# VectorE takes U's low part of odd blocks in the gate-building stage, and the mixing loop loads its latent state up front

**Profiler page.** One profiled execution on the slowest core, in us unless ns is written; L12 is line 12 of the kernel. 1 busy time (PEld: TensorE's weight loads), 2 busy tenths in 40 slices (PEclk: granted clock), 3 DMA queues, 4 the chain that ended last, 5 costly groups with the idle time before them and its releaser, 6 DMA issues. The chain is left out here.

```text
span 3613.5 us, 50302 instructions
## 1 busy us (share of the span) xinstructions
PE 3330.6 (92%) x17854; PEld 2994.0 (83%) x17854; DVE 2813.8 (78%) x4693; ACT 1252.5 (35%) x2299; POOL 1653.7 (46%) x1014
## 2 busy tenths in 40 slices
PE   5989969599799999899999999999799999999997
PEld 2989959554799999899899999999688888888886
DVE  3555237497477799999787888886699999999998
ACT  2331135233322221222666666665222222222221
POOL 0000012111111477776777777776365556555550
PEclk8999979799899999999999999999899999999999
DMA  4235334452111477776788888888999999999994
GB/s 170 101 129 174 109 105 146 161 147 88 53 36 36 148 246 251 239 248 213 273 315 316 320 321 322 317 317 299 321 365 366 360 375 365 367 360 369 371 363 161
DMA packets 379005, 880.27 MB, mean 244 GB/s; under 512 B 32530, under 2 KB 198946, under 8 KB 375682
## 3 DMA queue, kind: packets, MB, share of 16 engines
q1 hardware_dynamic: 256004, 390.58, 33.0%
q0 software_dynamic: 115600, 423.31, 31.9%
q10 hardware_dynamic: 7280, 65.01, 4.7%
HBM read 740.61 MB, written 138.18 MB: 243 GB/s over the span
## 5 line engine op out<-in xcount | busy, mean ns | idle before, releaser
L1842 POOL DMA_INDIRECT hT<-peer_v,hT x372 | 547.2, 1471 | 444.7 <-DVE hrow L1863 329.4
L1702 PE MATMUL ps<-h_hi,u_hi 128*128 128x384 f32 x2048 | 701.7, 343 | 37.5 <-POOL u_lo L1591 29.8
L1702 PE MATMUL ps<-h_lo,u_hi 128*128 128x384 f32 x2048 | 691.1, 337 | 0.0
L1702 PE MATMUL ps<-h_hi,u_lo 128*128 128x384 f32 x2048 | 690.5, 337 | 0.0
L1965 PE MATMUL ps<-v_hi,a_hi 128*128 128x512 f32 x1536 | 598.7, 390 | 22.9 <-DVE ga_rest L1880 20.4
L1965 PE MATMUL ps<-v_hi,ga_rest 128*128 128x512 f32 x1536 | 598.3, 389 | 0.0
L1965 PE MATMUL ps<-vw_rest,a_hi 128*128 128x512 f32 x1536 | 598.3, 389 | 0.0
L1863 DVE SCALAR_TENSOR_TENSOR hrow<-hT,dots,hrow 128x1024 f32<-128x1024 f32 x372 | 457.3, 1285 | 0.0
L1591 POOL TENSOR_TENSOR u_lo<-uw,u_hi 128x1024 fp32r<-128x1024 f32 x126 | 334.0, 2651 | 202.4 <-ACT u_hi L1499 201.2
L1702 PEld LDWEIGHTS ps<-h_hi,u_hi 128*128 128x128 f32 x2048 | 390.7, 191 | 41.5 <-issue 38.7
L1587 POOL DMA_INDIRECT hT<-u_rows,hT x212 | 342.6, 1616 | 120.5 <-DVE dots L1612 71.0
(11 more groups left out here) (327 smaller groups left out, 5660.4 us busy)
## 6 DMA issues: line engine op xcount, KB each, us to landing
uw<-u_T SPq DMA_DIRECT2D x128, 512.0 KB, 4.2
vw<-peer_v SPq DMA_DIRECT2D x128, 512.0 KB, 9.0
s_d<-so SPq DMA_DIRECT2D x256, 192.0 KB
gates_d<-big ACTq DMA_DIRECT2D x24, 2048.0 KB, 9.7
gt<-gates_d SPq DMA_DIRECT2D x32, 1536.0 KB, 28.6
ga<-s_d SPq DMA_DIRECT2D x128, 384.0 KB, 9.7
wmr<-w_modT SPq DMA_DIRECT2D x32, 512.0 KB, 4.1
tok_d<-st SPq DMA_DIRECT2D x54, 216.0 KB, 4.1
```

Source lines behind the costliest of these rows:

```text
L1702: mm = pe.matmul(g.ps[4 + 2 * s + b][:, 0:HALF], u[s][:, k, :], h[:, k, b * HALF:(b + 1) * HALF], start=(k == 0 and i == 0), stop=(k == KD ...
L1842: pool.indirect_dma_start(rows[n % NU], None, g.v_rows, bass.IndirectOffsetOnAxis(ap=g.pick[m % GT][:, m // GT:m // GT + 1], axis=0)).then ...
```

**Timings so far.**

| what | value |
|---|---|
| time, median of 3 | 3614.45 us (3613.23 to 3616.29) |
| the profiled execution's own time, and its span | 3615.19 us, 3613.5 us |
| granted TensorE clock, mean | 0.966 |
| TensorE busy from 1800 to 2400 us, per 100 us | 92.21 to 95.71 us |
| VectorE busy, 1600 to 1700 and 1800 to 1900 us | 99.07 and 82.30 us |
| GpSimd busy, 1800 to 1900 us | 76.66 us |
| TensorE waits for `u_lo` of GpSimd, whole run | 29.8 us, 12 times, all before 1700 us |
| TensorE waits for ScalarE's scaled one-hots, 1700 to 1800 us | 7.8 us, 4 times |
| GpSimd subtraction (line 1591) | x126, mean 2651 ns, median 2416 ns |
| ScalarE scaling of one-hots (line 1551) | x768, mean 389 ns |
| a VectorE fp32 addition of 128x1024 on the chain that ended last (line 1896) | 1.24 us |
| DMA share, 1800 to 1900 us | 0.89, 324 GB/s |

**Reference program.**

```python
def chunk_scan(q, k, v, log_a, s0, include_diag):     # the mixer's scan, s0: context zeros, latent cached
    ...
    y_inter = jnp.einsum('bcihn,bchpn->bcihp', qc * jnp.exp(cum).astype(dt)[..., None], starts)
    return (y_intra + y_inter).reshape(b, t, h, p), final

def peer(h, wq, keys, u_tab, v_tab):
    ...
    idx = jnp.take_along_axis(cand_idx, pos, axis=-1)
    g = jax.nn.softmax(top, axis=-1).astype(h.dtype)
    ...
        act = jax.nn.gelu(jnp.einsum('tkd,td->tk', u_tab[ix], hx))
        return jnp.einsum('tk,tkd->td', gx * act, v_tab[ix])
```

**Patch.** In blocks 60 to 123 the subtraction for odd blocks goes to VectorE, behind the third one-hot group of each pair of blocks, with its own semaphore `u_lo_mid`; even ones stay on GpSimd. TensorE and the load of U wait on the semaphore that belongs to the block. The gathers before block 60 are spread up to block 58 instead of 55. In the mixing loop the latent state has buffers of its own (the retention part borrows `gained`) and is loaded behind the first tile; the load of the output weights `wo` waits until the first tile has landed.

```diff
@@ mix_tokens
+        sf_latent = sb("sflatent", [P, W_])
+        f_state = lambda n: sf_latent if n == 1 else sf[n % 2]
+        r_state = lambda n: sr_latent if n == 1 else sr[n % 2]
...
+        sr_latent = gained[0:HD].rearrange("p k (f d) -> p k f d", f=2)
...
             load(0)
+            sp.dma_start(sf_latent[:], g.ssd_fwd_T).then_inc(latent_in, 16)
+            sp.dma_start(sr_latent[:, :, 0, :], g.ret_fwd_T.rearrange("n (h d) -> n h d", h=HEADS)).then_inc(latent_in, 16)
...
-                    sp.wait_ge(states_out, 32)
-                    sp.dma_start(sf[1][:], g.ssd_fwd_T).then_inc(states_out, 16)
-                    sp.dma_start(sr[1][:, :, 0, :], g.ret_fwd_T.rearrange("n (h d) -> n h d", h=HEADS)).then_inc(states_out, 16)
...
+            act.wait_ge(loaded[0], 96)
             act.dma_start(wo[:], g.w_out.rearrange("(k p) n -> p k n", p=P)).then_inc(wo_in, 16)
...
                 if n == 1:
-                    dve.wait_ge(states_out, 64)
+                    dve.wait_ge(latent_in, 32)
+                if n == 2:
+                    dve.wait_ge(states_out, 32)
...
                 elif n == 1:
-                    pe.wait_ge(states_out, 64)
+                    pe.wait_ge(latent_in, 32)
@@ hidden_and_gates
                 if e < H1:
-                    turn = slots_between(U1, 6, H1 - 4, e)
+                    turn = slots_between(U1, 6, H1 - 1, e)
...
-                if e + 2 < NE:
+                if e + 2 < NE and (e % 2 == 0 or not H1 <= e + 2 < H2):
                     low(e + 2)
...
+            def low(e):
+                dve.wait_ge(u_hi_ready, e + 1)
+                dve.tensor_tensor(u_lo[e % 2][:], uw[e % 2][:], f(u_hi[e % 2][:]), ALU.subtract).then_inc(u_lo_mid, 1)
...
                 for i in range(THREE):
                     group(p * THREE + i)
+                    if i == 2:
+                        low(H1 + 2 * p + 1)
                     n = dots(n, many * (i + 1) // THREE - many * i // THREE)
...
-                        half(m * 4 + (H1 + k), k % 2, b)
+                        if k % 2 == 0:
+                            half(m * 4 + (H1 + k), 0, b, False, u_lo_ready, 0, m * 2 + (H1 + k // 2 + 1))
+                        else:
+                            half(m * 4 + (H1 + k), 1, b, False, u_lo_mid, 0, m * 2 + (k // 2 + 1))
```

More of the change, by code:

```diff
@@ L958, in mix_tokens @@
         g1, wo, gained = sb("g1", [P, D]), sb("wo", [P, KD, D]), sb("gained", [P, KD, P])
+        sr_latent = gained[0:HD].rearrange("p k (f d) -> p k f d", f=2)
         xn = gained[:].rearrange("p k c -> p (k c)")
-        gn_in, nw_in, wo_in, g1_in = sem("gnin"), sem("nwin"), sem("woin"), sem("g1in")
+        gn_in, nw_in, wo_in, g1_in, latent_in = sem("gnin"), sem("nwin"), sem("woin"), sem("g1in"), sem("latent")
         rs_ready, xn_ready, turned, tile_ready, last_root, last_ms = sem("rs"), sem("xn"), sem("turned"), sem("tile"), sem("lroot"), sem("lms")
@@ L1008, in _ @@
                     load_x(n + 1)
+            sp.wait_ge(states_out, 32)
             for s in range(2):
@@ L1017, in _ @@
                     pool.wait_ge(inter_done, n - 1)
-                pool.tensor_copy(sr[s][:, :, 1, :], h8(g.SBr[:, b, :])).then_inc(sr_copied, 1)
+                pool.tensor_copy(r_state(n)[:, :, 1, :], h8(g.SBr[:, b, :])).then_inc(sr_copied, 1)
                 pool.wait_ge(gates_ready, n + 1)
@@ L1087, in states @@
                 if n == 1:
-                    dve.wait_ge(states_out, 64)
+                    dve.wait_ge(latent_in, 32)
+                if n == 2:
+                    dve.wait_ge(states_out, 32)
                 if n:
                     dve.wait_ge(inter_done, n)
-                dve.tensor_tensor(h8(scaled[:]), h8(sf[s][:]), row8(g.CD, n, 0), ALU.mult)
-                link(dve.tensor_tensor(h8(scaledr[0:HD, :]), sr[s][:, :, 0, :], heads_bcast(g.CD[0:HD, NT, 0:8]), ALU.mult))
+                dve.tensor_tensor(h8(scaled[:]), h8(f_state(n)[:]), row8(g.CD, n, 0), ALU.mult)
+                link(dve.tensor_tensor(h8(scaledr[0:HD, :]), r_state(n)[:, :, 0, :], heads_bcast(g.CD[0:HD, NT, 0:8]), ALU.mult))
                 dve.tensor_tensor(sf[o][:], scaled[:], rec[s][:, 2 * W_:], ALU.add)
@@ L1192, in inter @@
                     c, cols = c_in[s][:, gr, :], slice(gr * 256, (gr + 1) * 256)
-                    pe.matmul(g.ps[0][:, cols], c, sf[s][:, cols], start=True, stop=True)
+                    pe.matmul(g.ps[0][:, cols], c, f_state(n)[:, cols], start=True, stop=True)
                     pe.matmul(g.ps[1][:, cols], c, g.SB[:, b, cols], start=True, stop=True)
@@ L1196, in inter @@
                     mm = pe.matmul(g.ps[2 + h // 4][:, (h % 4) * P:(h % 4 + 1) * P], qT[s][:, h, :],
-                                   sr[s][:, h].rearrange("p f d -> p (f d)"), start=True, stop=True)
+                                   r_state(n)[:, h].rearrange("p f d -> p (f d)"), start=True, stop=True)
                 mm.then_inc(inter_done, 1)
@@ L1459, in hidden_and_gates @@
         u_hi_ready, u_lo_ready, s_done, act_done = g.u_hi_ready, g.u_lo_ready, sem("s"), sem("act")
+        u_lo_mid = sem("ulomid")
         top_ready, exp_done, sel_ready, turned, sel_copied = sem("top"), sem("exp"), sem("sel"), sem("turned"), sem("selc")
@@ L1477, in store, with load, both @@
                 sp.dma_start(g.s_d[bass.ds(e, 1), :, b * HALF:(b + 1) * HALF].rearrange("o p t -> p (o t)"), so[b][:]).then_inc(so_stored[b], 16)
-            def load(e, s):
-                sp.wait_ge(u_lo_ready, e - 1)
+            def load(e, s, freed, many):
+                sp.wait_ge(freed, many)
                 sp.dma_start(uw[s][:], g.u_T[bass.ds(e, 1)].rearrange("o p k c -> p (o k) c")).then_inc(u_loaded[s], 16)
[L1482 to L1488, removed]
+            load(2, 0, u_lo_ready, 1)
+            load(3, 1, u_lo_ready, 2)
+            def both(j, s):
+                for b in range(2):
+                    store(j * 2 + s, b)
+            for j0, j1, base in ((0, H1 // 2 - 1, 3), (H2 // 2 - 1, NE // 2 - 2, 3 - PAIRS)):
+                if j0:
+                    with sp.Fori(H1 // 2 - 1, H2 // 2 - 1) as j:
+                        both(j, 0)
+                        load(j * 2 + 4, 0, u_lo_ready, j + (2 + H1 // 2))
+                        both(j, 1)
+                        load(j * 2 + 5, 1, u_lo_mid, j + (2 - H1 // 2))
+                with sp.Fori(j0, j1) as j:
+                    for s in range(2):
+                        both(j, s)
+                        load(j * 2 + (s + 4), s, u_lo_ready, j * 2 + (s + base))
             for e in range(NE - 4, NE):
@@ L1694, in _, with half @@
         def _(pe):
-            def half(e, s, b, first=False):
+            def half(e, s, b, first=False, split=u_lo_ready, base=0, many=None):
                 if b == 0:
-                    pe.wait_ge(u_lo_ready, e + 1)
+                    pe.wait_ge(split, e + (base + 1) if many is None else many)
                 if not first:
@@ L1704, in half, with hidden @@
                 mm.then_inc(s_done, 1)
-            def hidden(e, s, first=False):
-                half(e, s, 0, first)
+            def hidden(e, s, first=False, base=0):
+                half(e, s, 0, first, u_lo_ready, base)
                 half(e, s, 1, first)
@@ L1738, in _ @@
                             product(m * (2 * THREE) + (k // 2 * THREE + i), k // 2 * THREE + i)
-                        half(m * 4 + (H1 + k), k % 2, b)
+                        if k % 2 == 0:
+                            half(m * 4 + (H1 + k), 0, b, False, u_lo_ready, 0, m * 2 + (H1 + k // 2 + 1))
+                        else:
+                            half(m * 4 + (H1 + k), 1, b, False, u_lo_mid, 0, m * 2 + (k // 2 + 1))
             with pe.Fori(H2 // 2, NE // 2) as j:
-                hidden(j * 2, 0)
-                hidden(j * 2 + 1, 1)
+                hidden(j * 2, 0, False, -PAIRS)
+                hidden(j * 2 + 1, 1, False, -PAIRS)
 VO = GT * NSEL - V1
```

**Forecast.** TensorE, about 95% busy and waiting for scaled one-hots, was taken to bound the gate-building blocks. Gate stage 25 plus mixing loop's head 8 minus delayed selection 2 made 31 us less: 3583 us, range 3566 to 3602.

**Outcome.** Change in run time: -0.42%.

The changed kernel takes 3600.38 us (median of 5 runs, 3597.35 to 3605.51), the kernel before in the same comparison 3614.66 us: the ratio is 0.9958, 95% interval 0.9945 to 0.9971, so 14 to 15 us less. The profiled execution's span is 3596.6 us against 3613.5 us, at a granted clock of 0.967 against 0.966. The forecast was 31 us less.

What follows compares the result with a forecast made beforehand.

Steps and rivals of the forecast that it cites:

- late one-hots and late rows bound the stage, with 42 us to win from TensorE's waits: Gate-building blocks: TensorE idles for scaled one-hots, late because VectorE awaits gathered rows; about 42 us can be won.
- the gathers behind GpSimd's subtractions would start earlier, worth 25 us: Gate-building blocks: 32 subtractions of about 2.4 us leave GpSimd, gathers behind start earlier; 25 of 42 us expected back.
- VectorE's new subtraction stands in the shadow of ScalarE's scalings: Gate-building blocks: the subtraction, right behind a one-hot pair, is hidden by ScalarE's eight scalings of 0.39 us.
- The prediction's own way to slower: Gate-building blocks: in-order VectorE is the limit, TensorE waits 40 us more, less the head's 8: 3646 us; slower 0.06.
- VectorE's load hardly grows: Gate-building blocks: VectorE gains 40 us of subtractions, but one-hot pairs no longer beside GpSimd's subtraction save 2.2 us each.
- The mixing loop's head, 8 us: Mixing loop's start: latent-state wait goes, first-tile wait shrinks 6 us, perhaps 2 us return through late output weights; net 8.
- VectorE's wait of 4.58 us: Mixing loop's head: VectorE's 4.58 us wait for the latent state was to go.
- The 2 us for late output weights: Mixing loop's head: perhaps 2 us of the gain return because the output weights land late.
- VectorE sets the end of the blocks before the gate stage: Before the gate blocks: TensorE's 29.8 us wait for GpSimd may shrink, but VectorE, 99% busy, sets that end.
- the 2 us loss: Before the gate blocks: gathers spread three blocks later may delay the selection by 2 us.

**Why the prediction was right in direction and off in size.**

The main cause: in the gate-building stage the relief of GpSimd and the price on VectorE cancelled, because the relief shortened one stretch of the round that paces the stage and the subtraction lengthened another; what remained was the mixing loop's head. The direction came from the head alone; the stage, from which 25 of the 31 us were forecast, gave nothing. With the head's change alone the kernel took 3603.66 us against 3617.15 us; with everything, 3600.38 against 3614.66 us. Taken apart in the gate stage: 764.6 us with all subtractions on GpSimd, 737.2 us with the odd ones taken off GpSimd and VectorE's cut to 8 of 1024 columns, 762.3 us with VectorE doing them in full. So the relief gave 27.4 us and VectorE's work took 25.1 us of it. Each is the length of one profiled execution, and the same gate stage took 761.1 us in the kernel before, so they hold to a few us.

The same in VectorE's order, where each round of two blocks makes three groups of one-hots with the dot products of gathered rows between them. Averages of the first 31 rounds, in us, from the groups' starts in the timelines:

| kernel | first group to second | second to third | third to the next first | round |
|---|---|---|---|---|
| all subtractions on GpSimd | 6.07 | 11.36 | 6.28 | 23.71 |
| odd ones off GpSimd, 8 columns on VectorE | 5.18 | 11.71 | 5.98 | 22.87 |
| odd ones on VectorE in full (the change) | 5.44 | 11.44 | 6.87 | 23.74 |

The relief shows most behind the first group, whose rows had been gathered behind GpSimd's odd subtraction; the price shows behind the third group, where VectorE's subtraction stands.

Step by step:

- **That late one-hots and late rows bound the stage, with 42 us to win from TensorE's waits: right in the wait, too low in size.** With the four late gathers of each pair of blocks issued ahead of GpSimd's subtraction, VectorE's waits for rows (127.7 us in the changed kernel) and TensorE's for one-hots (37.9 us) were gone between 1800 and 2420 us, the stage fell from 762.3 to 711.2 us and the kernel took 3548.19 us, 0.9808 of the kernel before. That is 51 us: TensorE's waits in the stage fell from 43.5 to 5.4 us, and its busy time also fell, from 718.5 to 703.5 us, at a granted clock of 0.99 against 0.98.
- **That the gathers behind GpSimd's subtractions would start earlier, worth 25 us: near in size, 27.4 us, taken by itself.** The 25 us were chosen within the 42 and not worked out, so the nearness is in part luck. The forecast overlooked that the even subtraction, which waits for ScalarE, stays ahead of the row that VectorE uses before its third one-hot group. GpSimd waited 207.3 us for ScalarE's split in the changed kernel, against 97.3 us before.
- **That VectorE's new subtraction stands in the shadow of ScalarE's scalings: wrong, and this is the step that failed.** It was put at no cost, against the scaling of the group just made, and beside that scaling it does run (1844.98 to 1846.20 us, the scaling from 1843.96 to 1846.42, in one pair of blocks read from the trace). But behind it in VectorE's order everything else is late: three dot products and the next one-hots move back by 1.13 us (from 1844.98 to 1846.11 us), and on those hang ScalarE's next scaling, its split, GpSimd's subtraction, the gather, and VectorE's own next group, a loop of 23.70 us in that pair, where TensorE by itself needs an estimated 22.0 us per pair. Cut to a sliver, it gave back 25.1 us of the stage and about 31 us of the time; done twice, it cost 39 us more, 1.23 us per pair. The prediction's own way to slower, 32 delays of 1.24 us on an in-order VectorE, was near this price; it left out the relief that paid for it.
- **That VectorE's load hardly grows: right, and beside the point.** Its busy time is 2811.8 us against 2813.8 us, with 32 subtractions of 1.22 us more: the one-hots fell from a mean of 1572 to 1516 ns, the dot products on the one buffer from 1339 to 1245 ns. A pair of one-hots beside GpSimd's even subtraction still takes 4.56 us instead of 2.36. The Trainium skill's page "SBUF — State Buffer", in "Who interferes with whom", says that a VectorE instruction with two SBUF inputs contends with a GpSimd instruction that reads SBUF. The trace agrees: the one-hots, which read two SBUF tiles, take 2.2 us longer beside a GpSimd subtraction of 2.93 us.
- **The mixing loop's head, 8 us: mis-sized, 13 us.** TensorE's wait for the first tile fell from 21.84 to 13.60 us, 8.2 us instead of 6. From there to TensorE's first product of the latent tile it took 17.65 instead of 22.30 us, 4.65 us less, where the forecast had VectorE's wait of 4.58 us go; of that wait 1.91 us are left, now for the tile's own loads. The 2 us for late output weights never came: TensorE's first product with them waited 1.18 us, for ScalarE's copy, as before.

These two lines of the changed kernel's timeline show the waits that are left, 13.60 and 1.91 us (start us, us, instruction, idle before):

```profile
682.23 1.22 PE L1200 MATMUL ps<-sf,mxC 128*128 128x256 f32 x2 [13.60 <-DMA mxzg<-tok_d]
...
699.86 0.69 DVE L1098 TENSOR_TENSOR scaled<-sflatent,CD 128x512 f32<-128x512 f32 x1 [1.91 <-DMA mxzg<-tok_d]
```

- **That VectorE sets the end of the blocks before the gate stage: right for the changed kernel; the 2 us loss: wrong in sign, 3.6 us were gained.** In the kernel before, TensorE was the last there: VectorE's last copies of the selection start at 1722.6 us at the latest, and TensorE turned to it at 1725.3 us without a wait for it. In the changed kernel TensorE's wait for GpSimd's low part fell from 29.8 to 13.9 us, and it then stood waiting for the selection, here among the waits of 1680 to 1715 us:

```profile
PE ps L1753 <- DVEq L1678: 19.5, 1, 19.5
```

What stays open: with VectorE's subtraction moved into the time in which it had waited for a row, ahead of the third group, the kernel took 3594.28 us, 0.994 of the kernel before, and the stage lost only 2.8 us. VectorE's waits ahead of that group fell by 42.8 us, but as much new waiting came up: 31.5 us for the rows behind the first and the third group, and 10.6 us of the subtraction itself for ScalarE's split. So the loop that was read in one pair is not the only limit near this pace, and what makes those other rows late was not isolated.

**What to carry to other kernels.**

Before calling an added operation hidden, follow the queue that it stands in once around: if what comes behind it feeds another in-order engine that feeds this one's next wait, it can cost most of its length, here 0.8 to 1.2 us of 1.22 us per round, although the engine idles some 4 us in every round. When an engine waits for a transfer, look first at what stands ahead of that transfer in the queue that issues it: here the order of four gathers and one subtraction was worth 51 us of the stage (32 us with all subtractions on GpSimd), the relief of their engine 27 us, nearly all of it spent on the engine that relieved it.

**What the runs showed of the hardware.**

Of the changed kernel, the row gathers issued in 1800 to 2460 us took 7.2 and 7.6 us from issue to landing in the median, by buffer (the list of DMA issues; last number in us):

```profile
big<-u_rows,hT POOLq DMA_INDIRECT x147, 7.6
hT<-u_rows,hT POOLq DMA_INDIRECT x72, 7.2
```

The row that is gathered first behind GpSimd's subtraction was mostly used 6 to 8 us after its gather began, but 9.4 to 10.4 us after it in every fourth pair, where a gate store of 2 MB had been issued about 11 us before its use; that the store delays the row was not tested. The subtraction of 128x1024 takes 1.22 us on VectorE against a median of 2.42 us on GpSimd in the kernel before; the Trainium skill's page "GPSIMD Engine Reference", in "Engine selection", puts two-input elementwise work on GpSimd at about twice VectorE's time, and the trace agrees with 1.98.

A gather also occupies GpSimd itself, and for how long goes with what VectorE does beside it: in 1800 to 2400 us of the changed kernel the 56 gathers beside an idle VectorE took 0.94 to 0.96 us each, the 94 beside a VectorE that was busy for over 90% of them 0.94 to 1.99 us, 1.77 us in the median. What in VectorE's work holds them up was not tested.
